# Expert products in plain fp32, half-tile weights in two buffers loaded a round ahead, passes in the order of their numbers

## The chip, the cores and the metric

The kernel runs on one core of one Trainium2 chip. The metric is the device time of one execution in microseconds (us); lower is better. The engines are TensorE (PE: matrix products and transposes), VectorE (DVE), ScalarE (ACT), GpSimd (POOL) and SyncE (SP). SP and POOL mostly start transfers here: SP's go through a hardware queue (q1), POOL's through a software queue (q0).

## The reference, cut to what matters

The program is one inference step of a two-layer backbone (model width 1024). 640 tokens (128 context, 512 latent) pass in each layer through a norm, an input projection, two kinds of attention, an output projection, and then a mixture of experts, which is the part that the change touches:

```python
def moe(h, w_router, b_router, w_gate, w_up, w_down):      # 16 experts in 4 groups, D_EXPERT = 256
    ...                                                    # top-1 group, then top-2 experts inside it
    for e in range(N_EXPERTS):
        hid = jax.nn.silu(h @ w_gate[e]) * (h @ w_up[e])
        out = out + combine[..., e:e + 1] * (hid @ w_down[e])
    return out
```

Each token goes to two experts, so there are 1280 rows of expert work in a layer. All data are float32. An expert's gate and up weights are 1024 x 512 numbers (2.10 MB), its down weights 256 x 1024 (1.05 MB).

## The kernel before, in words

The expert stage runs as 18 passes per layer (`MOE_TILES`). There are ten **full tiles** (`("full", j)`, 128 rows of one expert) and eight **pairs** (`("pair", q)`, two half tiles of 64 rows, each of an expert of its own). The list `SCHED` sets the order: before, full 0, pair 0, full 1, pair 1, ..., full 7, pair 7, full 8, full 9. How many half tiles are in use depends on the routing; the indices of unused ones lie out of bounds, so their gathers move nothing, but their products are still computed.

The code is written by hand per engine, and every engine works strictly in its own order:

- **PE**, pass n: `gate_up(n)` (gate and up products), `x_transposes(n+1)` (needs the gathered rows `xg` of the next pass), `down(n-1)` (down products of the pass before), `hid_transposes(n)`. In pass 0 it also runs `slot_weights()`, small products from which DVE makes `row_i` and `w_slot`, then signals `ws_ready`.
- **ACT and DVE** copy the transposed rows out of PSUM (`xT`), compute silu and the product `hid`, copy `hidT`, and scale the result into `ysb` (`ys`).
- **SP** loads the weights of full tiles in six units of 512 KB each (`weights(j, units)`: units 0 to 3 gate and up, 4 and 5 down). Full tiles alternate between two sets of six slots, and the slot must have been used by full tile j-2.
- **POOL** starts the indirect transfers: `rows(n)` gathers the rows of pass n (`xg`, two buffers), `pair_gate_up(q)` gathers the gate and up weights of a pair (2 x 2.10 MB), `pair_down(q)` its down weights (4 x 0.52 MB), and `store_rows(n)` scatters the results to `ye_d`. A pair has one buffer (`pair_gu`, `pair_dn`), so `pair_gate_up(q)` waits for the gate and up products of pair q-1, and `pair_down(q)` for its down products.

Two ways of multiplying are in use. Pairs and full tile 0's gate and up products are plain fp32 (`pe.matmul` on `raw` and `xT`; PE shows two records for each). All other products of full tiles are split: ACT writes `hi` (`moe_hi`), DVE writes `lo` (`moe_lo`), the same is done to `xT` and `hidT`, and `pass3` issues three products for each one. Full tiles 1 to 9 do this for gate and up, all ten for down.

Of the kernel before, what the change touches and what calls it, by code (L numbers as in the profile page):

```python
# [66 lines left out]
SCHED = []  # L67
for _j in range(N_FULL):
    SCHED += [("full", _j)] + [("pair", i) for i in PAIRS[_j:_j + 1]]
assert len(SCHED) == MOE_TILES  # L70
IS_FULL = [kind == "full" for kind, _ in SCHED]
IS_PLAIN = [not full or n == 0 for n, full in enumerate(IS_FULL)]
N_SPLIT_BEFORE = [n - sum(IS_PLAIN[:n]) for n in range(MOE_TILES)]
# [7 lines left out]
for _n in range(MOE_TILES):  # L81
    if _n + 1 < MOE_TILES and IS_FULL[_n + 1]:
        SPLITS += [("e", SCHED[_n + 1][1], k) for k in range(4)]
    if IS_FULL[_n]:
        SPLITS += [("e", SCHED[_n][1], k) for k in range(4, MU)]
# [51 lines left out]
def program(nc, w_stream, w_gu, w_dn, x_in, c_cols, params, b_mod2, vecs, g_norm2, da_kc, da_vc, na_kc, na_vc, na_bias,  # L137
# [3 lines left out]
    with ctx:  # L141
# [18 lines left out]
        raw, lo, hi = [], [], []  # L160
        for s in range(SLOTS):
            off = top[0]
            raw.append(at(f"raw{s}", [P, 2, 512], F32))
            lo.append(nc.alloc_sbuf_tensor_at(f"lo{s}", [P, 2, 512], F32R, offset=off))
            hi.append(at(f"hi{s}", [P, 2, 512], F32R))
# [14 lines left out]
        xT_hi = in_lo("xT_hi", [P, KC, P], F32R, 0)  # L180
        xT_lo = in_lo("xT_lo", [P, KC, P], F32R, 4)
# [4 lines left out]
        hidT_hi = in_lo("hidT_hi", [P, 2, P], F32R, 18)  # L186
        hidT_lo = in_lo("hidT_lo", [P, 2, P], F32R, 19)
# [135 lines left out]
        for s, (place, kb, kb_hi) in enumerate([(at, 28, 32), (at, 40, 44), (at, 48, 52), (at, 36, 56), (in_hi, 0, 4),  # L323
                                                (in_hi, 8, 12)]):
            raw.append(place(f"raw{SLOTS + s}", [P, 2, 512], F32, kb=kb))
            lo.append(place(f"lo{SLOTS + s}", [P, 2, 512], F32R, kb=kb))
            hi.append(place(f"hi{SLOTS + s}", [P, 2, 512], F32R, kb=kb_hi))
        pair_gu = [at("pair_gu0", [P, KC * 512], F32, 60), at("pair_gu1", [P, KC * 512], F32, 76)]
        pair_dn = [[at("dn_a0", [P, D], F32, 20), at("dn_a1", [P, D], F32, 24)],
                   [in_hi("dn_b0", [P, D], F32, 16), dn_b1]]  # L330
# [32 lines left out]
        gu_loaded = Signal("pair_gu_loaded", 2 * N_PAIR, 0, 16)  # L363
        dn_loaded = Signal("pair_dn_loaded", 4 * N_PAIR, 0, 16)
# [104 lines left out]
        xt_lo = Signal("xt_lo", 2 * (N_FULL - 1))  # L469
# [4 lines left out]
        ht_lo = Signal("ht_lo", N_FULL)  # L474
# [12 lines left out]

        def msplit(e, k):
            return SPLIT_NO["e", e, k]
# [62 lines left out]
        def _(sp):  # L552
# [9 lines left out]
            for l in range(DEPTH):  # L562
# [61 lines left out]
                def weights(j, units):  # L624
                    e = sp.value_load(etab[0:1, j:j + 1], min_val=0, max_val=N_EXP - 1)
                    for k in units:
                        w = mslot(j, k)
                        sp.wait_ge(used[w].sem, used[w].at(l, mload(j, k) - 1))
                        src = gu_rows[l, e, :, k * D:(k + 1) * D] if k < 4 else dn_rows[l, k - 4, e]
                        sp.dma_start(raw[w][:], src.rearrange("p (a b) -> p a b", b=512)).then_inc(loaded[w].sem, 16)  # L630
# [5 lines left out]
                if l + 1 < DEPTH:  # L636
                    for b in (1, 2):
                        sp.wait_ge(h_used[b].sem, h_used[b].at(l, 1))
# [16 lines left out]
        def _(po):  # L655
# [17 lines left out]
            for l in range(DEPTH):  # L673
# [104 lines left out]
                def pair_gate_up(q):  # L778
                    if q >= 1:
                        po.wait_ge(gu_used.sem, gu_used.at(l, q - 1))  # L780
                    for h in range(2):
                        c = 2 * PAIRS[q] + h
                        po.indirect_dma_start(pair_gu[h][:], None, w_gu, bass.IndirectOffsetOnAxis(eidx[:, 0, c:c + 1], 0),
                                              bounds_check=(l + 1) * N_EXP * P - 1, oob_is_err=False
                                              ).then_inc(gu_loaded.sem, 16)

                def pair_down(q):
                    if q >= 1:
                        po.wait_ge(dn_used.sem, dn_used.at(l, q - 1))
                    for k in range(2):  # L790
                        for h in range(2):
                            c = 2 * PAIRS[q] + h
                            po.indirect_dma_start(pair_dn[h][k][:], None, w_dn,
                                                  bass.IndirectOffsetOnAxis(eidx[:, 1 + k, c:c + 1], 0),
                                                  bounds_check=(2 * l + k + 1) * N_EXP * P - 1, oob_is_err=False
                                                  ).then_inc(dn_loaded.sem, 16)
# [11 lines left out]
                def store_rows(n):  # L808
                    po.wait_ge(y_act.sem, y_act.at(l, n))
                    po.wait_ge(y_dve.sem, y_dve.at(l, n))  # L810
                    if n == 0:
                        po.wait_ge(ws_ready.sem, ws_ready.at(l, 0))
                    po.indirect_dma_start(ye_d, bass.IndirectOffsetOnAxis(row_i[:, XD_COL[n]:XD_COL[n] + 1], 0),  # L813
                                          ysb[n % 2][:], None, bounds_check=2 * NT * P - 1,
                                          oob_is_err=False).then_inc(y_stored[n % 2].sem, 16)
# [1534 lines left out]
```

## Time and profile before

| | us |
|---|---|
| median of 3 runs (1748.35 to 1754.57) | 1750.34 |
| the profiled execution, its own time | 1751.04 |
| its span in the trace | 1749.3 |
| expert stage, layer 0, first product to end of the last | 621.23 to 871.4 |
| expert stage, layer 1, first product to end of the last | 1487.32 to 1718.1 |

The median and the span are the same program; all times in a trace are counted from the start of the span. The two expert stages are 481 us of it.

### The profile page before, as it was taken

To read this page: it belongs to the slowest core of one execution; us is meant where nothing else is said; L and a number is where in the kernel's file an instruction comes from. 1 tells how busy PE (TensorE), PEld (TensorE's weight loads), DVE (VectorE), ACT (ScalarE), POOL (GpSimd) and SP (SyncE) were. 2 spreads that over 40 slices of the span, in tenths; PEclk is the share of its full clock that TensorE was granted. 3 is DMA by queue.
4 is the path that set the end of the run, shared out by engine and by line. 5 is a ranking of instruction groups with operands and counts; after the bars stand their busy time and mean duration, and the time that the engine had idled before them with its cause. 6 is when DMAs were issued, how large, how long until landed. Compare 5 with 4: busy or idle time off the path is not lost.

```text
span 1749.3 us, 21782 instructions
## 1 busy us (share of the span) xinstructions
PE 1560.0 (89%) x8212; PEld 1120.2 (64%) x8212; DVE 922.4 (53%) x1747; ACT 715.0 (41%) x1351; POOL 292.4 (17%) x325
## 2 busy tenths in 40 slices
PE   4999999999999885789868999999999998669992
PEld 2777777777877642345546777767778787335551
DVE  2476656346565632435665756643565565243565
ACT  4544553355422222424644355525453222233551
POOL 1000000011100023345300000001111001244540
PEclk9999999999999987989979999999999998889996
DMA  9531225434636497985534512353446433978645
GB/s 347 207 126 46 73 88 178 148 112 154 216 122 255 153 359 271 374 355 197 192 151 162 199 55 73 115 182 126 127 139 217 147 118 146 381 281 320 200 144 224
DMA packets 90648, 327.06 MB, mean 187 GB/s; under 512 B 20768, under 2 KB 20832, under 8 KB 87856
## 3 DMA queue, kind: packets, MB, share of 16 engines
q1 hardware_dynamic: 50832, 185.10, 29.6%
q0 software_dynamic: 39568, 137.96, 21.3%
q10 hardware_dynamic: 144, 2.62, 0.4%
q8 instruction: 65, 1.06, 0.3%
q14 instruction: 39, 0.32, 0.1%
HBM read 345.98 MB, written 42.11 MB: 222 GB/s over the span
## 4 chain that ended last, share of the span: by engine, by line
PE 78%; DMA 8%; DVE 5%; issue 5%; POOL 2%; ACT 2%; SPq 1%; POOLq 0%; DVEq 0%; ACTq 0%
PE ps L1840 17%; PE ps L1842 17%; PE ps L1841 17%; PE ps L1832 5%; PE ps L2169 5%; DMA pair_gu<-w_gu,eidx 3%; DMA xg<-h_d,inv_i 3%; PE ps L2210 3%; PE ps L1992 2%; PE ps L1974 2%; PE ps L1799 2%; PE ps L2052 2%; PE ps L2153 2%; PE ps L2026 1%; PE ps L2100 1%
## 5 line engine op out<-in xcount | busy, mean ns | idle before, releaser
L1840 PE MATMUL ps<-hi,hT_hi 128*128 128x512 f32 x960 | 394.4, 411 | 5.5 <-ACT o_a L1055 3.0
L1842 PE MATMUL ps<-hi,hT_lo 128*128 128x512 f32 x960 | 378.3, 394 | 0.0
L1841 PE MATMUL ps<-lo,hT_hi 128*128 128x512 f32 x960 | 377.7, 393 | 0.0
L1192 DVE TENSOR_TENSOR lo<-raw,hi 128x1024 fp32r<-128x1024 f32 x218 | 258.3, 1221 | 106.4 <-ACT hi L852 104.6
L852 ACT ACTIVATE hi<-raw 128x1024 fp32r<-128x1024 f32 x218 | 218.9, 1054 | 135.1 <-DMA raw<-w_stream 135.1
L1840 PEld LDWEIGHTS ps<-hi,hT_hi 128*128 128x128 f32 x960 | 182.9, 191 | 63.5 <-issue 19.4
L1842 PEld LDWEIGHTS ps<-hi,hT_lo 128*128 128x128 f32 x960 | 182.2, 190 | 40.2
L1841 PEld LDWEIGHTS ps<-lo,hT_hi 128*128 128x128 f32 x960 | 183.3, 191 | 32.8
L2169 PE MATMUL ps<-pair_gu,xT 128*64 128x512 f32 x512 | 121.2, 628 | 25.6 <-DMA pair_gu<-w_gu,eidx 25.6
L2169 PEld LDWEIGHTS ps<-pair_gu,xT 128*64 128x64 f32 x512 | 38.4, 145 | 97.4 <-issue 97.4
L2210 PE MATMUL ps<-dn_a,hidT 128*64 128x512 f32 x128 | 61.6, 626 | 37.3 <-issue 37.3
L1713 DVE TENSOR_TENSOR hid<-ps,silu_g 128x256 f32<-128x256 f32 x36 | 15.3, 424 | 141.6 <-ACT silu_g L1143 119.2
L1032 ACT ACTIVATE e_da<-ps,neg_m 128x640 f32<-128x640 f32 (+1 forms) x80 | 55.9, 704 | 72.5 <-DVE neg_m L1451 72.4
L1451 DVE TENSOR_REDUCE neg_m<-ps 128x1 f32<-128x640 f32 (+1 forms) x80 | 53.7, 713 | 57.6 <-PE ps L1981 38.2
L1143 ACT ACTIVATE silu_g<-ps 128x256 f32<-128x256 f32 x36 | 13.8, 383 | 153.6 <-PE ps L2169 60.8
L813 POOL DMA_INDIRECT ye_d<-ysb,row_i x36 | 39.7, 1103 | 195.7 <-DVE ysb L1687 178.2
L1307 DVE TENSOR_REDUCE ssum<-sq 128x8 f32<-128x512 f32 x40 | 27.3, 685 | 81.2 <-ACT stg L949 81.2
L1134 ACT ACTIVATE ysb<-ps,w_slot 128x512 f32<-128x512 f32 x36 | 24.8, 688 | 109.0 <-PE ps L2210 69.2
L948 ACT ACTIVATE sq<-ps 128x512 f32<-128x512 f32 x40 | 23.9, 598 | 107.9 <-PE ps L1842 107.9
L1687 DVE TENSOR_SCALAR ysb<-ps,w_slot 128x512 f32<-128x512 f32 x36 | 27.0, 750 | 73.1 <-PE ps L2210 50.5
L888 ACT ACTIVATE pT_na<-ps 128x384 f32<-128x384 f32 (+1 forms) x80 | 31.8, 446 | 76.8 <-PE ps L1832 76.8
L1748 PE MATMUL ps<-rope_c,ident 128*128 128x256 f32 x184 | 51.7, 432 | 12.5 <-DMA y<-ye_d 12.5
(305 smaller groups left out, 2777.0 us busy)
## 6 DMA issues: line engine op xcount, KB each, us to landing
raw<-w_stream SPq DMA_DIRECT2D x112, 512.0 KB, 3.6
raw<-w_gu SPq DMA_DIRECT2D x80, 512.0 KB, 12.3
raw_m<-w_stream SPq DMA_DIRECT2D x68, 512.0 KB, 5.3
raw<-w_dn SPq DMA_DIRECT2D x40, 512.0 KB
bias_na<-na_bias POOLq DMA_DIRECT2D x32, 384.0 KB, 3.4
sg<-sg_d POOLq DMA_DIRECT2D x8, 1280.0 KB, 9.1
y<-ye_d SPq DMA_DIRECT2D x20, 512.0 KB, 7.5
raw_p<-w_stream SPq DMA_DIRECT2D x16, 512.0 KB, 15.9
```

The lines of the kernel that those rows point to most:

```text
L813: po.indirect_dma_start(ye_d, bass.IndirectOffsetOnAxis(row_i[:, XD_COL[n]:XD_COL[n] + 1], 0), ysb[n % 2][:], None, bounds_check=2 * NT * ...
L852: act.activation(hi[s][:], raw[s][:], ACT.Copy).then_inc(is_hi.sem, 1)
L1032: act.activation(e_da[:, i % 2, m, 0:nk], ps_flat[:, m * 1024:m * 1024 + nk], ACT.Exp, bias=neg_m[:, 2 * (i % 2) + m:2 * (i % 2) + m + 1], ...
L1192: dve.tensor_tensor(lo[s][:], raw[s][:], hi[s][:].bitcast(F32), ALU.subtract).then_inc(is_lo.sem, 1)
L1451: dve.tensor_reduce(neg_m[:, c:c + 1], ps_flat[:, m * 1024:m * 1024 + nk], AX.X, ALU.max, negate=True).then_inc(mx_done.sem, 1)
L1748: pe.matmul(ps[:, bank, 0:4 * HD], ident[:], rope_c[:].rearrange("p a b -> p (a b)"), start=True, stop=True)
L1832: ins = pe.transpose(ps[:, 5 + n % 2, j * P:(j + 1) * P], src, ident[:])
L1840: pe.matmul(out, w_hi, m_hi, start=first, stop=False)
L1841: pe.matmul(out, w_hi, m_lo, start=False, stop=False)
L1842: return pe.matmul(out, w_lo, m_hi, start=False, stop=last)
L2169: ins = pe.matmul(ps[cs, 0, :], xT[:, kc, cs], pair_gu[h][:, kc * 512:(kc + 1) * 512], start=(kc == 0), stop=(kc == KC - 1))
L2210: ins = pe.matmul(ps[cs, 2 + c, :], hidT[:, k, cs], pair_dn[h][k][:, c * 512:(c + 1) * 512], start=(k == 0), stop=(k == 1))
```

## The change

1. `SCHED` now is full 0, full 1, pair 0, full 2, pair 1, ..., full 7, pair 6, full 8, full 9, pair 7.
2. All products of full tiles are plain fp32. The splits by ACT and DVE in the expert stage are gone.
3. Pairs have two buffers each (`pair_gu[q % 2]`, `pair_dn[q % 2]`). The second set of slots for full tiles moves into the `hi` tiles of the six stream slots, which makes the room.
4. POOL issues `rows(1)` before the first pair's weights, and then pair 0's down weights, pair 1's gate and up weights and pair 1's down weights in one go, behind a wait on `ws_ready`. Later `pair_gate_up(q+2)` follows the products of pair q. Stores are issued an iteration later.
5. SP does not wait for `h_used` before full tile 1's weights.

```diff
-SCHED = []
-for _j in range(N_FULL):
-    SCHED += [("full", _j)] + [("pair", i) for i in PAIRS[_j:_j + 1]]
+SCHED = [("full", 0)]
+for _q in range(N_PAIR - 1):
+    SCHED += [("full", _q + 1), ("pair", PAIRS[_q])]
+SCHED += [("full", j) for j in range(N_PAIR, N_FULL)] + [("pair", PAIRS[N_PAIR - 1])]
...
+        for s in range(MU):
+            raw.append(nc.alloc_sbuf_tensor_at(f"raw{SLOTS + s}", [P, 2, 512], F32, offset=hi_off[s]))
+        pair_gu = [[at("gu_a0", [P, KC * 512], F32, 60), at("gu_b0", [P, KC * 512], F32, 76)],
+                   [at("gu_a1", [P, KC * 512], F32, 28), at("gu_b1", [P, KC * 512], F32, 44)]]
...
 # POOL
                 def pair_gate_up(q):
-                    if q >= 1:
-                        po.wait_ge(gu_used.sem, gu_used.at(l, q - 1))
+                    if q >= 2:
+                        po.wait_ge(gu_used.sem, gu_used.at(l, q - 2))
...
                 def pair_down(q):
-                    if q >= 1:
-                        po.wait_ge(dn_used.sem, dn_used.at(l, q - 1))
+                    if q >= 2:
+                        po.wait_ge(dn_used.sem, dn_used.at(l, q - 2))
...
                 rows(0)
                 if l + 1 < DEPTH:
-                    for b in (0, 2):
+                    for b in range(3):
                         po.wait_ge(h_used[b].sem, h_used[b].at(l, 1))
+                rows(1)
                 po.wait_ge(eidx_ready.sem, eidx_ready.at(l, 0))
                 pair_gate_up(0)
-                rows(1)
+                po.wait_ge(ws_ready.sem, ws_ready.at(l, 0))
+                pair_down(0)
+                pair_gate_up(1)
+                pair_down(1)
                 if l + 1 < DEPTH:
                     load_par(l + 1)
                 for n in range(MOE_TILES):
                     if n + 2 < MOE_TILES:
                         rows(n + 2)
-                    if n in PAIR_AT[:-1]:
-                        pair_gate_up(PAIR_AT.index(n) + 1)
-                    if n >= 1:
-                        store_rows(n - 1)
-                    if n == 1:
-                        pair_down(0)
-                    if n - 1 in PAIR_AT[:-1]:
-                        pair_down(PAIR_AT.index(n - 1) + 1)
...
+                    if n - 1 in PAIR_AT[:-2]:
+                        pair_gate_up(PAIR_AT.index(n - 1) + 2)
+                    if n >= 2:
+                        store_rows(n - 2)
+                    if n - 2 in PAIR_AT[:-2]:
+                        pair_down(PAIR_AT.index(n - 2) + 2)
...
 # PE, full tiles
-                            if IS_PLAIN[n]:
-                                ins = pe.matmul(ps[:, 0, :], xT[:, kc, :], raw[w][:, j, :], start=(kc == 0), stop=(kc == KC - 1))
-                            else:
-                                ins = pass3(ps[:, 0, :], xT_hi[:, kc, :], xT_lo[:, kc, :], hi[w][:, j, :], lo[w][:, j, :],
-                                            kc == 0, kc == KC - 1)
+                            ins = pe.matmul(ps[:, 0, :], xT[:, kc, :], raw[w][:, j, :], start=(kc == 0), stop=(kc == KC - 1))
...
-                                ins = pass3(ps[:, 2 + c, :], hidT_hi[:, k, :], hidT_lo[:, k, :], hi[w][:, c, :],
-                                            lo[w][:, c, :], k == 0, k == 1)
+                                ins = pe.matmul(ps[:, 2 + c, :], hidT[:, k, :], raw[w][:, c, :], start=(k == 0), stop=(k == 1))
```

The first place is POOL at the start of layer 0's expert stage. These rows of the kernel before follow the gather of `xg` for pass 0; `xg_69` and `xg_251` are the two row buffers, `pair_gu_246` and `pair_gu_247` the gate and up weights of the two halves, and `dn_a`, `dn_b` their down weights.

```order
L783 DMA pair_gu_246<-w_gu,eidx 128x4096 [waits eidx_ready,h_used2,h_used0]
L783 DMA pair_gu_247<-w_gu,eidx 128x4096
L773 DMA xg_69<-h_d,inv_i 128x1024
L662 DMA par<-params 128x642
L773 DMA xg_251<-h_d,inv_i 128x1024 [waits xt_done]
L773 DMA xg_69<-h_d,inv_i 128x1024 [waits xt_done]
L783 DMA pair_gu_246<-w_gu,eidx 128x4096 [waits pair_gu_used]
L783 DMA pair_gu_247<-w_gu,eidx 128x4096
L813 DMA ye_d<-ysb_252,row_i 1280x1024 [waits ws_ready,y_dve,y_act]
L793 DMA dn_a_248<-w_dn,eidx 128x1024
L793 DMA dn_b_250<-w_dn,eidx 128x1024
L793 DMA dn_a_249<-w_dn,eidx 128x1024
```

The gather of pass 2's rows (the second `xg_251`) stood there ahead of pair 0's down weights and of pair 1's weights.

In the changed kernel the gathers of pass 0, of pass 1 and of pair 0's gate and up weights come first, and then these rows follow; `xg_241` at the end is the gather of pass 2.

```order
L778 DMA dn_a_234<-w_dn,eidx 128x1024 [waits ws_ready]
L778 DMA dn_b_236<-w_dn,eidx 128x1024
L778 DMA dn_a_235<-w_dn,eidx 128x1024
L778 DMA dn_b_70<-w_dn,eidx 128x1024
L767 DMA gu_a_232<-w_gu,eidx 128x4096
L767 DMA gu_b_233<-w_gu,eidx 128x4096
L778 DMA dn_a_237<-w_dn,eidx 128x1024
L778 DMA dn_b_239<-w_dn,eidx 128x1024
L778 DMA dn_a_238<-w_dn,eidx 128x1024
L778 DMA dn_b_240<-w_dn,eidx 128x1024
L646 DMA par<-params 128x642
L757 DMA xg_241<-h_d,inv_i 128x1024 [waits xt_done]
```

Ten weight transfers now stand between `ws_ready` and the gather of pass 2's rows.

The second place is PE behind the gate and up products of pass 1. Before, that pass is pair 0, and full tile 0's down products are split.

```order
L2169 MATMUL ps<-pair_gu_247,xT 64x512
L2153 MATMUL ps<-ident,xg_251 128x128 [waits xg_loaded0]
L2153 MATMUL ps<-ident,xg_251 128x128 x7
L1840 MATMUL ps<-hi_63,hidT_hi 128x512 [waits w_lo,ht_lo]
L1841 MATMUL ps<-lo_62,hidT_hi 128x512
L1842 MATMUL ps<-hi_63,hidT_lo 128x512
L1840 MATMUL ps<-hi_63,hidT_hi 128x512
```

Now pass 1 is full tile 1 (`raw_227` is its last gate and up unit), and the order of the steps is as before.

```order
L2127 MATMUL ps<-raw_227,xT 128x512
L2104 MATMUL ps<-ident,xg_241 128x128 [waits xg_loaded0]
L2104 MATMUL ps<-ident,xg_241 128x128 x7
L2142 MATMUL ps<-raw_61,hidT 128x512 [waits w_loaded4,ht_act]
L2142 MATMUL ps<-raw_61,hidT 128x512
L2142 MATMUL ps<-raw_64,hidT 128x512 [waits w_loaded5]
L2142 MATMUL ps<-raw_64,hidT 128x512
L2158 MATMUL ps<-ident,hid 128x128 [waits hid_done]
L2158 MATMUL ps<-ident,hid 128x128
L2118 MATMUL ps<-gu_a_230,xT 64x512 [waits pair_gu_loaded0,hid_done,xt_act]
```

Four products stand where twelve stood, and the transposes of pass 2 (`xg_241`) are still ahead of them.

## Rows read from the trace of the kernel before

**Rows 1.** Waits of PE in layer 0's stage: total us, times, longest.

```profile
PE ps L2210 <- issue: 19.3, 1, 19.3
PE ps L2169 <- DMA pair_gu<-w_gu,eidx: 17.9, 3, 8.3
```

**Rows 2.** The same in layer 1's stage.

```profile
PE ps L2210 <- issue: 18.0, 1, 18.0
```

**Rows 3.** Windows: us, busy by engine (instructions), PEclk, DMA share, GB/s.

```profile
660.00:670.00 10.00, 0.00 (x0) 0.00 (x0) 0.00 (x0) 0.00 (x0) 0.00 (x0) 0.50 0.99 390
...
780.00:872.00 92.00, 89.64 (x427) 54.06 (x425) 50.93 (x60) 47.89 (x72) 42.11 (x35) 1.00 0.60 198
```

**Rows 4.** DMA queues, 800 to 860 us: packets, MB, share.

```profile
q0 software_dynamic: 3744, 2.02, 11.3%
```

**Rows 5.** DMA queues, 652 to 660 us.

```profile
q0 software_dynamic: 185, 2.77, 82.7%
q1 hardware_dynamic: 167, 0.62, 19.0%
```

**Rows 6.** DMA queues, 664 to 672 us.

```profile
q0 software_dynamic: 464, 1.68, 51.3%
q1 hardware_dynamic: 460, 1.67, 50.9%
```

**Rows 7.** Timeline of PE, layer 0: start, us, line, tiles, count, idle before.

```profile
621.23 7.13 PE L2182 MATMUL ps<-raw,xT 128*128 128x512 f32 x16
634.88 1.97 PE L2153 MATMUL ps<-ident,xg 128*128 128x128 f32 x8 [6.51 <-DMA xg<-h_d,inv_i]
675.81 1.08 PE L2210 MATMUL ps<-dn_a,hidT 128*64 128x512 f32 x1 [19.34 <-issue]
```

**Rows 8.** Timeline of POOL, layer 0.

```profile
646.93 0.99 POOL L783 DMA_INDIRECT pair_gu<-w_gu,eidx  x1 [8.33 <-PE ps L2169]
```

**Rows 9.** Timeline of PE, layer 1.

```profile
1487.32 7.13 PE L2182 MATMUL ps<-raw,xT 128*128 128x512 f32 x16
1497.55 1.09 PE L2153 MATMUL ps<-ident,xg 128*128 128x128 f32 x8 [3.10 <-DMA xg<-h_d,inv_i]
...
1536.62 1.08 PE L2210 MATMUL ps<-dn_a,hidT 128*64 128x512 f32 x1 [17.99 <-issue]
```

**Rows 10.** Timeline of POOL, layer 1.

```profile
1508.97 0.99 POOL L783 DMA_INDIRECT pair_gu<-w_gu,eidx  x1 [8.57 <-PE ps L2169]
```

**Rows 11.** Timeline of DVE: `w_slot`, after which it signals ws_ready, layers 0 and 1.

```profile
638.34 0.17 DVE L1719 TENSOR_SCALAR w_slot<-ps 128x18 f32<-128x18 f32 x1
...
1500.12 0.17 DVE L1719 TENSOR_SCALAR w_slot<-ps 128x18 f32<-128x18 f32 x1
```

**Rows 12.** Timeline of PE: a full tile's split down products, then its gate and up products.

```profile
689.42 0.48 PE L1840 MATMUL ps<-hi,hidT_hi 128*128 128x512 f32 x1
...
692.40 0.48 PE L1840 MATMUL ps<-hi,xT_hi 128*128 128x512 f32 x1
...
697.71 0.39 PE L1842 MATMUL ps<-hi,xT_lo 128*128 128x512 f32 x1
```

**Rows 13.** The chain that ended last: start, us, what.

```profile
675.81 5.45 PE ps L2210 x16
...
1596.59 7.02 PE ps L2169 x32
...
1617.90 7.02 PE ps L2169 x32
```

**Rows 14.** Timeline of ACT and DVE at the ends of the stages.

```profile
871.60 0.69 ACT L1134 ACTIVATE ysb<-ps,w_slot 128x512 f32<-128x512 f32 x1 [0.18 <-PE ps L1842]
...
873.16 0.74 DVE L1687 TENSOR_SCALAR ysb<-ps,w_slot 128x512 f32<-128x512 f32 x1
...
1718.16 0.69 ACT L1134 ACTIVATE ysb<-ps,w_slot 128x512 f32<-128x512 f32 x1 [3.00 <-PE ps L1842]
```

**Rows 15.** DMA queues, 696 to 780 us.

```profile
q0 software_dynamic: 4465, 23.14, 68.6%
```

More of the change, by code:

```diff
@@ L66 @@
 PAIRS = list(range(N_PAIR))
-SCHED = []
-for _j in range(N_FULL):
-    SCHED += [("full", _j)] + [("pair", i) for i in PAIRS[_j:_j + 1]]
-assert len(SCHED) == MOE_TILES
+SCHED = [("full", 0)]
+for _q in range(N_PAIR - 1):
+    SCHED += [("full", _q + 1), ("pair", PAIRS[_q])]
+SCHED += [("full", j) for j in range(N_PAIR, N_FULL)] + [("pair", PAIRS[N_PAIR - 1])]
+assert len(SCHED) == MOE_TILES and len(PAIRS) == N_PAIR
 IS_FULL = [kind == "full" for kind, _ in SCHED]
-IS_PLAIN = [not full or n == 0 for n, full in enumerate(IS_FULL)]
-N_SPLIT_BEFORE = [n - sum(IS_PLAIN[:n]) for n in range(MOE_TILES)]
 PAIR_AT = [n for n in range(MOE_TILES) if not IS_FULL[n]]
@@ L80 @@
 SPLITS = [("u", u) for u in range(NU)]
[L81 to L85, printed above, removed]
 SPLIT_NO = {key: n for n, key in enumerate(SPLITS)}
@@ L321, in program @@
                  in_junk("w_tab2", [P, 2 * NT, MOE_TILES], F16, 0.5)]
[L323 to L330, printed above, removed]
+        for s in range(MU):
+            raw.append(nc.alloc_sbuf_tensor_at(f"raw{SLOTS + s}", [P, 2, 512], F32, offset=hi_off[s]))
+        pair_gu = [[at("gu_a0", [P, KC * 512], F32, 60), at("gu_b0", [P, KC * 512], F32, 76)],
+                   [at("gu_a1", [P, KC * 512], F32, 28), at("gu_b1", [P, KC * 512], F32, 44)]]
+        pair_dn = [[[at("dn_a00", [P, D], F32, 20), at("dn_a01", [P, D], F32, 24)],
+                    [in_hi("dn_b00", [P, D], F32, 16), dn_b1]],
+                   [[in_hi(f"dn_{c}1{k}", [P, D], F32, 8 * h + 4 * k) for k in range(2)] for h, c in enumerate("ab")]]
         xg = [in_lo("xg0", [P, D], F32, 8), xg1]
@@ L362, in program @@
         used = [Signal(f"w_used{s}", W_USES[s] + FULL_USES, 0, 1, 1) for s in range(MSLOTS)]
-        gu_loaded = Signal("pair_gu_loaded", 2 * N_PAIR, 0, 16)
-        dn_loaded = Signal("pair_dn_loaded", 4 * N_PAIR, 0, 16)
+        gu_loaded = [Signal(f"pair_gu_loaded{b}", N_PAIR, 0, 16) for b in range(2)]
+        dn_loaded = [Signal(f"pair_dn_loaded{b}", 2 * N_PAIR, 0, 16) for b in range(2)]
         gu_used = Signal("pair_gu_used", N_PAIR)
@@ L1138, in _ @@
                     after = n + 1 if n + 1 < MOE_TILES else None
-                    if after is not None and IS_FULL[after]:
-                        for k in range(4):
-                            moe_hi(SCHED[after][1], k)
                     act.wait_ge(*gate_up_done(l, n))
@@ L1150, in _ @@
                     act.wait_ge(ht_done.sem, ht_done.at(l, n))
[L1151 to L1154 removed]
+                    act.activation(hidT[:], ps[:, 7, 0:2 * P].rearrange("p (a b) -> p a b", b=P), ACT.Copy).then_inc(ht_act.sem, 1)
                     if after is None and l + 1 < DEPTH:
@@ L1708, in _ @@
                     nxt = n + 1 if n + 1 < MOE_TILES else None
-                    if nxt is not None and IS_FULL[nxt]:
-                        for k in range(4):
-                            moe_lo(SCHED[nxt][1], k)
                     dve.wait_ge(silu_done.sem, silu_done.at(l, n))
                     dve.tensor_tensor(hid[:], ps[:, 0, D_EXP:2 * D_EXP], silu_g[:], ALU.mult).then_inc(hid_done.sem, 1)
-                    if nxt is not None and not IS_PLAIN[nxt]:
-                        x_lo(nxt)
                     if n == 0:
@@ L2197, in down @@
                         pe.wait_ge(y_dve.sem, y_dve.at(l, n - 1))
+                    q = PAIR_AT.index(n) if kind == "pair" else None
                     for k in range(2):
```

99 lines of the change are left out of this document (30 added, 69 removed).

## The prediction

> **What bounds the kernel now.** I first read the waits of PE inside the two expert stages, since nothing outside them is edited. In layer 0 PE stood 19.3 us before pair 0's down products and 17.9 us in three waits for pair weights [rows 1]; in layer 1 the first of these is 18.0 us [rows 2]. Then I asked from windows what the queues did meanwhile: in the middle of the long wait the engines moved 390 GB/s and PE's granted clock was 0.50, while from 780 us on PE is busy 89.64 of 92 us at clock 1.00 with only 198 GB/s moved [rows 3]. So each stage has two parts: a start bound by transfers, and a rest bound by PE. The cause of the turn is that late pairs carry nothing: from 800 to 860 us three pairs' gathers were issued, but POOL's queue moved 2.02 MB in all [rows 4], where one pair in use has 6.29 MB (2 x 2.10 and 4 x 0.52).
>
> How the two queues share is what the rest hangs on. From 652 to 660 us, with a pair's gate and up weights in POOL's queue, that queue moved 2.77 MB (346 GB/s) and SP's 0.62 MB (78 GB/s) [rows 5]; from 664 to 672 us, with down weights, 1.68 and 1.67 MB (210 and 209 GB/s) [rows 6]. POOL's queue serves in order: the gather for pass 1, behind pair 0's weights, kept PE waiting 6.51 us [rows 7] in layer 0 and 3.10 us in layer 1 [rows 9].
>
> **The products.** Full tile 0's 16 plain records take 7.13 us [rows 7]; without the overhang of the last one, 7.0 us. The split gate and up products of a full tile run from 692.40 to about 698.0, 5.6 us; split down products from 689.42 to 692.26 (0.14 us before the next gate and up), 2.85 us [rows 12]. Plain down products are 8 records at 7.0/16 us, 3.5 us. So the edit costs PE 1.4 us per gate and up and 0.7 us per down. A round of pair and full tile, now 21.3 us (1596.59 to 1617.90) [rows 13], becomes 23.4 us. Removing the splits frees ACT and DVE, which PE did not wait for in these rounds: nothing gained there.
>
> **The start, layer 0.** Passes 0 and 1 no longer need the gather to wait behind a pair, so the transposes of pass 1 run 6.5 us earlier, and 0.9 us shorter at full clock (1.97 us before [rows 7], 1.09 us in [rows 9]'s case); w_slot, done at 638.5 [rows 11], comes at about 631.2. Only then does POOL start its burst: 2.10 MB down, 4.19 MB gate and up, 2.10 MB down, the parameters (0.33 MB), and behind these the rows of pass 2. PE runs full tile 1's gate and up products, ends them near 640, and stands at the transposes of pass 2, with full tile 0's down products, ready to run, queued behind them. That is the new wait. Its end: down 2.10/0.210 = 10.0 us; gate and up 4.19/0.346 = 12.1 us; second down between 5.1 us (alone at the sum of both queues, 415 GB/s) and 10.0 us (shared), taken as 8.6 us, because SP by then has full tile 3's units queued too, but runs dry before the end; parameters and rows 2.5 us. For start and landing I take what is left of the same path before: from the issue of pair 1's gate and up weights at 646.93 [rows 8] to pair 0's down products at 675.81 [rows 7] are 28.9 us, less 12.1, 10.0 and 1.0 us for the store between: 5.8 us; layer 1, 1508.97 [rows 10] to 1536.62 [rows 9], 27.65 us, leaves 4.3 us. Layer 0 with 5.1 us: 631.2 + 10.0 + 12.1 + 8.6 + 2.5 + 5.1 = 669.5.
>
> **The start, layer 1.** w_slot at 1500.3 [rows 11] comes 3.1 us earlier [rows 9], 1497.2. There are no parameters, so 1.0 us for the rows: 1497.2 + 10.0 + 12.1 + 8.6 + 1.0 + 4.3 = 1533.2.
>
> **From there to the end.** Pass 2's transposes 0.9 us, full tile 0's down products 3.5, hidT 0.3; eight rounds of 23.4 = 187.2, less 0.9 (the last pass has no next); the last down products with their wait 4.5: 195.5 us. After the 19.3 us wait the down products took 5.45 us [rows 13] instead of 3.5; for one longer wait I take 2.3 us. Full prefetch now has time: pair 2's gate and up weights are issued some 12 us after the wait ends and needed about 39 us later, so I see only 1.0 us of late waits, in layer 0. Ends: 669.5 + 195.5 + 2.3 + 1.0 = 868.3 and 1533.2 + 197.8 = 1731.0. Before, the ends were 871.4 and 1718.1 (ACT's ysb follows at 871.60 and 1718.16 [rows 14]). Differences: -3.1 and +12.9 us. DVE's last ysb started at 873.16, 1.6 us after ACT's [rows 14], held up by the next layer's splits behind hidT's; without hidT_lo I count 1.0 us less, and 0.6 us for last stores that move no rows. Sum: -3.1 + 12.9 - 1.6 = +8.2 us. On the profiled execution (1751.04, 0.7 us above the median of the three) this gives 1759.2, for the median 1758.5.
>
> The layers differ because layer 0 loses more to transfers before, and the plain products cost both the same: 9 x 1.4 + 10 x 0.7 = 19.6 us.
>
> **One rule against the row.** The row says that POOL's queue gave pair weights and down weights together 6.29 MB in 22.1 us, 285 GB/s, with SP's queue beside it [rows 5, 6]. The Trainium skill, DMA: Bandwidth & Descriptors, section Anatomy of one DMA (SWDGE), fits a software-queue transfer as 2.0 us plus bytes at 436 GB/s. By it, as an estimate, the 8.6 MB burst would be through in about 22 us, and the wait some 11 us shorter in each layer. By this case's rows that speed is shared with SP; the trace disagrees with the fit while both queues work.
>
> **Rivals.** (a) *The burst gets the whole rate.* If SP's loads finish early, POOL's queue takes all 415 GB/s: 9.2/0.415 = 22.2 us in place of 33.2, 8.65/0.415 = 20.8 in place of 31.7, so 11 us less in each layer and about 1736.6. This side decides for faster, from a burst above some 340 GB/s on (6.8 us less per layer). For it: the total does reach 390 GB/s [rows 3]. Against: nothing in the change slows SP, and it has three tiles of weights queued. (b) *The wait ends a little sooner*, second down weights at 5.1 us each, and SP's queue shorter: 3.5 us less per layer, 1751.5, no measurable change. For it: full tile 2's down units cannot be loaded until full tile 0's down products have run. (c) *Transfers bind later too.* From 696 to 780 us POOL's queue moved 23.14 MB [rows 15], 275 GB/s; a round with a pair in use wants about 7.0 MB, 25.4 us, over the 23.4 us of PE, and every gather of rows stands behind a pair's weights. If three rounds in layer 0 and two in layer 1 lose 2 us each, 1768.5. Against: half the stage is then free of weights, and the second buffers give slack first. (d) *No stall at pass 2*, if gathers of rows could overtake weights: each stage would be PE-bound, 23 us and more off each, near 1705; the 6.51 us wait speaks against it.
>
> **How the numbers follow.** Chances: forecast case 0.47, (a) 0.15, (b) 0.19, (c) 0.16, (d) 0.03. A difference under 0.3% (5.3 us) cannot be told from no change. Slower by more: the forecast nearly whole and (c), less what each sheds into the middle, 0.59; same: (b) and those edges, 0.22; faster: (a), (d) and a little, 0.19. The range goes from (a)'s upper part, 1738, to beyond (c) with a burst at the slowest bounds, 1776; the likeliest case alone spans 1752 to 1767.
>
> **What would show it.** Right: one wait of 26 to 34 us per layer at the transposes of pass 2, ended by xg; no wait above 3 us for pair weights after it; rounds of 23.4 us; full tiles' products in 16 and 8 plain records. Wrong: the wait under 20 us (a), further waits for xg or pair weights in the rounds after (c), rounds away from 23.4 us, or ACT and DVE's release shortening something outside the rounds.

## The result and the profile after

The changed kernel takes 1761.04 us (median of 10 runs, 1756.23 to 1764.46), the kernel before 1749.14 us (10 runs beside them, 1745.77 to 1755.52). The ratio is 1.0062, with a 95% interval of 1.0045 to 1.0078: slower by 11.9 us. The forecast was 1758.5 us. One execution of the changed kernel was profiled; its span is 1757.8 us, 8.5 us over that of before.

The page's first part, busy time by engine, shows what was removed. VectorE (DVE) was at 922.4 us and ACT at 715.0 us before; both lost more than 100 us. PE gained 22 us of busy time (1560.0 before) with 224 records fewer:

```profile
PE 1582.4 (90%) x7988; PEld 1071.4 (61%) x7988; DVE 760.7 (43%) x1579; ACT 609.8 (35%) x1239; POOL 260.9 (15%) x325
```

PE's waits in layer 0's expert stage (us in total, times, longest), which answer to [rows 1]:

```profile
PE ps L2104 <- DMA xg<-h_d,inv_i: 37.3, 4, 31.7
PE ps L2127 <- DMA raw<-w_gu: 0.9, 2, 0.5
```

and the same in layer 1's stage, which answer to [rows 2]:

```profile
PE ps L2104 <- DMA xg<-h_d,inv_i: 30.4, 1, 30.4
```

No wait for a pair's weights is left in either layer. In their place stands one wait per layer for the gathered rows of pass 2, longer than any before. The timeline of PE (start, us, line, tiles, count, idle before) has it behind full tile 1's gate and up products; it answers to [rows 7]:

```profile
621.70 7.13 PE L2127 MATMUL ps<-raw,xT 128*128 128x512 f32 x16
...
634.26 5.42 PE L2127 MATMUL ps<-raw,xT 128*128 128x512 f32 x12 [0.51 <-DMA raw<-w_gu]
671.42 1.97 PE L2104 MATMUL ps<-ident,xg 128*128 128x128 f32 x8 [31.75 <-DMA xg<-h_d,inv_i]
673.18 4.52 PE L2142 MATMUL ps<-raw,hidT 128*128 128x512 f32 x8
```

PE stands still from about 639.7 to 671.42 us. The eight products at 673.18 us are full tile 0's down products: their weights were long there, and they waited only because they come behind the transposes. What POOL did in that time stands in its own timeline:

```profile
631.79 0.99 POOL L778 DMA_INDIRECT dn_a<-w_dn,eidx  x1 [13.22 <-DVE w_slot L1678]
...
643.44 0.99 POOL L778 DMA_INDIRECT dn_b<-w_dn,eidx  x1 [0.30 <-issue]
644.43 0.61 POOL L646 DMA_DIRECT2D par<-params  x1
645.34 1.02 POOL L757 DMA_INDIRECT xg<-h_d,inv_i  x1 [0.30 <-issue]
```

The gather that PE wants was issued at 645.34 us and ended PE's wait 26.1 us later. The queues were full the whole time, as the window over the wait (us, busy by engine, PEclk, DMA share, GB/s) and the two queues from 645 to 669 us show:

```profile
640.00:671.00 31.00, 0.00 (x0) 0.00 (x0) 0.42 (x1) 0.10 (x1) 6.14 (x7) 0.57 0.99 406
```

```profile
q0 software_dynamic: 1117, 7.17, 72.2%
q1 hardware_dynamic: 800, 2.87, 29.7%
```

POOL's queue moved 7.17 MB in these 24 us, 299 GB/s; the gather of 0.52 MB is at the end of it. These are pair 1's weights, the parameters and the rows, for which the forecast's terms are 12.1, 8.6 and 2.5 us, together 23.2 us.

In layer 1, beside [rows 9]:

```profile
1483.42 7.13 PE L2127 MATMUL ps<-raw,xT 128*128 128x512 f32 x16
...
1529.95 1.97 PE L2104 MATMUL ps<-ident,xg 128*128 128x128 f32 x8 [30.39 <-DMA xg<-h_d,inv_i]
1531.71 5.34 PE L2142 MATMUL ps<-raw,hidT 128*128 128x512 f32 x8
```

Behind these waits PE is nearly always busy, but at longer products. In layer 0 two further waits for rows of over 1 us appear late:

```profile
756.22 1.09 PE L2104 MATMUL ps<-ident,xg 128*128 128x128 f32 x8 [1.10 <-DMA xg<-h_d,inv_i]
771.71 1.97 PE L2104 MATMUL ps<-ident,xg 128*128 128x128 f32 x8 [3.88 <-DMA xg<-h_d,inv_i]
```

The windows beside [rows 3] show the change from a part with full queues to one without:

```profile
690.00:780.00 90.00, 85.02 (x322) 35.76 (x322) 8.41 (x15) 17.27 (x37) 32.37 (x33) 0.96 0.99 399
780.00:869.00 89.00, 89.00 (x345) 37.65 (x342) 8.65 (x15) 17.57 (x37) 30.18 (x31) 1.00 0.50 169
```

The last `ysb` of each stage, beside [rows 14], starts on ACT at 876.50 us in layer 0 and at 1727.80 us in layer 1. I measure a stage from its first gate and up product to this, and call what lies between the two stages the middle:

| | stage, layer 0 | middle | stage, layer 1 |
|---|---|---|---|
| before | 250.4 | 615.7 | 230.8 |
| after | 254.8 | 606.9 | 244.4 |
| difference | +4.4 | -8.8 | +13.6 |

With 0.5 us ahead of the first stage and 1.1 us less behind the last, these make the 8.5 us between the two spans.

### The profile page after: what moved, and what is told of

The parts are those of the page before. It is cut to its first block, busy times and chain, and to the rows that moved or that the text cites. A ratio compares the mean times of both kernels' runs of the same rounds, so it can differ in the third digit from the quotient of the medians.

```text
span 1757.8 us, 21083 instructions
## 1 busy us (share of the span) xinstructions
PE 1582.4 (90%) x7988; PEld 1071.4 (61%) x7988; DVE 760.7 (43%) x1579; ACT 609.8 (35%) x1239; POOL 260.9 (15%) x325
## 4 chain that ended last, share of the span: by engine, by line
PE 82%; DMA 8%; DVE 5%; issue 2%; ACT 2%; POOL 1%; SPq 1%; POOLq 0%; ACTq 0%; DVEq 0%
PE ps L1791 14%; PE ps L1793 14%; PE ps L1792 14%; PE ps L2127 7%; PE ps L2118 6%; PE ps L1783 5%; DMA xg<-h_d,inv_i 5%; PE ps L2142 4%; PE ps L2150 3%; PE ps L1943 2%; PE ps L1925 2%; PE ps L2104 2%; PE ps L1750 2%; PE ps L2003 2%; PE ps L1699 1%
## 5 line engine op out<-in xcount | busy, mean ns | idle before, releaser
L1791 PEld LDWEIGHTS ps<-hi,hT_hi 128*128 128x128 f32 x960 | 181.3, 189 | 63.3 <-issue 19.4
L837 ACT ACTIVATE hi<-raw 128x1024 fp32r<-128x1024 f32 x106 | 108.5, 1054 | 135.4 <-DMA raw<-w_stream 135.4
L1166 DVE TENSOR_TENSOR lo<-raw,hi 128x1024 fp32r<-128x1024 f32 x106 | 127.5, 1220 | 61.6 <-ACT hi L837 61.4
L2127 PE MATMUL ps<-raw,xT 128*128 128x512 f32 x320 | 141.2, 593 | 0.9 <-DMA raw<-w_gu 0.9
L2118 PE MATMUL ps<-gu_a,xT 128*64 128x512 f32 x256 | 113.3, 595 | 0.0
L2118 PE MATMUL ps<-gu_b,xT 128*64 128x512 f32 x256 | 113.3, 595 | 0.0
L2104 PE MATMUL ps<-ident,xg 128*128 128x128 f32 x288 | 41.0, 288 | 67.7 <-DMA xg<-h_d,inv_i 67.7
L2127 PEld LDWEIGHTS ps<-raw,xT 128*128 128x128 f32 x320 | 59.1, 190 | 69.0 <-issue 66.4
L2104 PEld LDWEIGHTS ps<-ident,xg 128*128 128x128 f32 x288 | 34.4, 147 | 91.0 <-DMA xg<-h_d,inv_i 71.4
L1105 ACT ACTIVATE xT<-ps 128x512 f32<-128x512 f32 x72 | 39.4, 594 | 117.7 <-PE ps L2104 115.1
L2142 PE MATMUL ps<-raw,hidT 128*128 128x512 f32 x160 | 74.8, 612 | 0.0
```

Source lines behind the costliest of these rows:

```text
L837: act.activation(hi[s][:], raw[s][:], ACT.Copy).then_inc(is_hi.sem, 1)
L1166: dve.tensor_tensor(lo[s][:], raw[s][:], hi[s][:].bitcast(F32), ALU.subtract).then_inc(is_lo.sem, 1)
L1791: pe.matmul(out, w_hi, m_hi, start=first, stop=False)
L2104: ins = pe.transpose(ps[:, 5 + j, q * P:(q + 1) * P], xg[n % 2][:, c * P:(c + 1) * P], ident[:])
L2118: ins = pe.matmul(ps[cs, 0, :], xT[:, kc, cs], pair_gu[q % 2][h][:, kc * 512:(kc + 1) * 512], start=(kc == 0), stop=(kc == KC - 1))
L2127: ins = pe.matmul(ps[:, 0, :], xT[:, kc, :], raw[w][:, j, :], start=(kc == 0), stop=(kc == KC - 1))
```

## The experiments

The theory to test: the longest wait comes from where the gather of pass 2's rows stands in POOL's queue, behind 8.4 MB of weights; it has nothing to do with the products or the second buffers. Beside it the plain products cost up to 19.6 us a layer, less what they fill of waits. The rivals are that PE's wait is only the sum of bytes that the start of a stage needs, whatever their order, and that the products cost their whole price or nothing. The kernel before ran beside each set of experiments; its medians there were 1750.17, 1749.77 and 1748.82 us.

### Rows ahead of the burst

The changed kernel, with the gathers of passes 2 and 3 issued before the weights:

```diff
                 pair_gate_up(0)
+                rows(2)
+                rows(3)
                 po.wait_ge(ws_ready.sem, ws_ready.at(l, 0))
                 pair_down(0)
...
-                    if n + 2 < MOE_TILES:
+                    if 2 <= n and n + 2 < MOE_TILES:
```

> The changed kernel, but the gathers of the rows of passes 2 and 3 are issued right behind pair 0's gate and up weights, ahead of the burst. My theory (pass 2's rows wait only because they stand behind the burst in POOL's queue): the 31.7 us wait (layer 0) and the 30.4 us wait (layer 1) go, and a wait of 8 to 11 us appears at the transposes of pass 4, whose rows are now the first behind the burst; the kernel takes about 1728 us, 33 us less than the changed kernel. Rival (bytes: the same weights must come in anyway, so the wait only moves to pair weights or to pass 4 whole): a wait of 25 us or more stays, and the time is above 1750 us.

Measured: 1723.88 us (1722.04 to 1727.84), ratio to before 0.9842 (0.9825 to 0.9859), so 37.2 us below the changed kernel for the order of two gathers. The stages are 235.4 and 225.6 us. The 31.75 us wait is gone; the longest that is left stands before the transposes of pass 4, whose gather is now the first one behind the burst (PE's waits in layer 0, then its timeline):

```profile
PE ps L2106 <- DMA xg<-h_d,inv_i: 17.7, 5, 10.3
```

```profile
676.67 1.97 PE L2106 MATMUL ps<-ident,xg 128*128 128x128 f32 x8 [10.31 <-DMA xg<-h_d,inv_i]
```

The burst is the same as in the changed kernel; PE now has two more passes of work to do while it comes in. The rival's wait of 25 us or more did not come: the place in the queue is the cause, not the sum of the bytes. The run doesn't say how much of the wait the bytes of the burst make, and how much its ten issues and the wait for `ws_ready` ahead of them, since the gathers now stand ahead of all three.

### The second down weights behind the rows

A half step: only pair 1's down weights (2.1 MB) move behind the gathers of passes 2 and 3.

```diff
                 pair_gate_up(1)
+                rows(2)
+                rows(3)
                 pair_down(1)
...
-                    if n + 2 < MOE_TILES:
+                    if 2 <= n and n + 2 < MOE_TILES:
```

> The changed kernel, with the gathers of passes 2 and 3 issued between pair 1's gate and up weights and pair 1's down weights, so that only the second 2.10 MB of the burst stands behind them. My theory (the wait is the sum of what stands ahead in POOL's queue): both waits at pass 2's rows become shorter by what the second down weights took, 8 to 10 us, to 21 to 24 us, nothing new appears, and the time is about 1743 us. Rival (the wait is set by POOL issuing twelve transfers, 1.3 us each, or by the wait on ws_ready): the waits shrink by no more than the 5 us of four issues, above 1750 us.

Measured: 1746.92 us (1739.12 to 1750.75, 10 runs), ratio 0.9978 (0.9963 to 0.9993), 14.1 us below the changed kernel. PE's longest wait in layer 0 fell from 31.7 to 20.3 us, that in layer 1 from 30.4 to 23.9:

```profile
PE ps L2106 <- DMA xg<-h_d,inv_i: 25.5, 4, 20.3
```

I had expected 21 to 24 us of wait and 1743 us. The waits fell by 11.4 and 6.5 us for the 2.1 MB, on both sides of the 8.6 us that the prediction took for these weights; in layer 0 the parameters (0.33 MB) moved behind the gather too. Four issues less are worth 5.2 us, so the 6.5 us of layer 1 do not by themselves exclude the rival. POOL's timeline there does:

```profile
1496.93 0.99 POOL L757 DMA_INDIRECT xg<-h_d,inv_i  x1 [0.30 <-issue]
```

PE's wait ended at 1519.17 us, 22.2 us after this issue. The time lies behind the issue, in the queue.

### Also the rows of pass 4

The first experiment left a wait for pass 4's rows, so this one issues them ahead of the second down weights.

```diff
                 pair_gate_up(0)
+                rows(2)
+                rows(3)
                 po.wait_ge(ws_ready.sem, ws_ready.at(l, 0))
                 pair_down(0)
                 pair_gate_up(1)
+                rows(4)
                 pair_down(1)
...
-                    if n + 2 < MOE_TILES:
+                    if 3 <= n and n + 2 < MOE_TILES:
```

> The run with rows 2 and 3 ahead of the burst, and pass 4's rows placed between pair 1's gate and up weights and its down weights. My theory: the waits of 10.3 and 11.4 us at pass 4's rows go in both layers (its rows land near 34 us after the stage's start, before they are needed at 42); layer 1 gains all of it with the low clock behind it, 12 to 13 us, layer 0 only part, 3 to 8 us, because its later rounds with pairs in use are bound by transfers; about 1706 us. Rival (transfers bind the start in both layers): other waits take its place, 1718 us or more.

Measured: 1725.08 us (1722.0 to 1728.37), ratio 0.985 (0.9828 to 0.9871): no gain over the first experiment, where I had expected 18 us. The rival held. The single waits of 10.3 and 11.4 us went, and smaller ones came in their place (the second and third of these lines lie outside the stage, and were 9.4 and 5.4 us in the first experiment):

```profile
PE ps L2107 <- DMA xg<-h_d,inv_i: 15.2, 7, 5.3
PE ps L1702 <- DMA y<-ye_d: 9.5, 1, 9.5
PE ps L2095 <- DVE one_p L1635: 5.4, 2, 5.0
PE ps L2130 <- DMA raw<-w_gu: 2.5, 3, 1.4
```

In layer 0 seven waits for rows make 15.2 us, and three for weights 2.5 us; the stages are 235.9 and 224.6 us, as in the first experiment (235.4 and 225.6). From 640 to 760 us the queues moved 415 GB/s on the mean in both runs, as full as they ever were, so the same bytes bind this part in both orders, and moving one more gather only moved the wait. In layer 1, where the theory had a gain of 12 to 13 us, the stage is 1.0 us shorter; from 1495 to 1560 us the means are 418 and 420 GB/s.

### The products alone

The kernel before, with all products plain and its order and its single pair buffer kept (the switch for the gate and up products, and PE's down products; ACT's and DVE's splits are dropped as in the change):

```diff
-IS_PLAIN = [not full or n == 0 for n, full in enumerate(IS_FULL)]
+IS_PLAIN = [True] * MOE_TILES
...
-                                ins = pass3(ps[:, 2 + c, :], hidT_hi[:, k, :], hidT_lo[:, k, :], hi[w][:, c, :],
-                                            lo[w][:, c, :], k == 0, k == 1)
+                                ins = pe.matmul(ps[:, 2 + c, :], hidT[:, k, :], raw[w][:, c, :], start=(k == 0), stop=(k == 1))
```

> The kernel before with only one part of the change: all expert products plain fp32, and no splits by ScalarE and VectorE; buffers, order of passes and transfers as before. My theory (plain products cost TensorE 1.4 us per gate and up and 0.7 us per down, hidden where transfers bind): rounds of 23.4 us in the PE-bound part, 10 to 11 us more in layer 0 and 14 to 15 us more in layer 1, about 1774 us. Rival 1 (never hidden): 39 us more, about 1788 us. Rival 2 (the splits were in the way, so their loss pays for it): 1749 us or less.

Measured: 1759.8 us (1754.14 to 1766.33, 8 runs), ratio 1.0051 (1.0038 to 1.0064). I had expected 1774, 14 us more; the two rivals (1788 us, and 1749 us or less) are excluded. The rounds did grow to 23.39 us, but the stages grew by only 7.3 and 12.0 us, not 19.6 (this profiled execution was the longest of its runs, so the parts of it are upper values). PE's waits in layer 0 shrank, from the 19.3 and 17.9 us of [rows 1]:

```profile
PE ps L2186 <- issue: 16.3, 1, 16.3
PE ps L2146 <- DMA pair_gu<-w_gu,eidx: 11.7, 3, 6.5
```

So in the part of a stage that transfers bind, longer products fill waits. The whole change is 1761.0 us, this part of it alone 1759.8: the rest of the change, taken together, was worth nothing that shows.

### The price of the products with the starts mended

To see what the kernel before could do, I first moved one issue in it: pair 0's down weights ahead of pair 1's gate and up weights. That removes the 19.3 and 18.0 us of [rows 1, 2] without any second buffer.

```diff
+                    if n == 0:
+                        po.wait_ge(ws_ready.sem, ws_ready.at(l, 0))
+                        pair_down(0)
                     if n in PAIR_AT[:-1]:
                         pair_gate_up(PAIR_AT.index(n) + 1)
...
-                    if n == 1:
-                        pair_down(0)
```

> The kernel before, split products and single buffers, with one step moved: pair 0's down weights are issued as soon as ws_ready is signalled, ahead of pair 1's gate and up weights. My theory (the long wait of the kernel before was an order of the queue, not a lack of buffers): the 19.3 and 18.0 us waits at the down products go, 5 to 9 us of waits for pair 1's gate and up weights appear instead, and the time is about 1722 us, 28 us less than before. Rival (single buffers are the cause, so the wait only moves): 1745 us or more.

Measured: 1717.13 us (1709.96 to 1720.26), ratio 0.9816 (0.9794 to 0.9838), 5 us below what I had expected. The long waits at the down products are gone, and waits of 6.0 and 6.1 us for pair 1's gate and up weights stand in their place, as the theory has it; the rival is excluded. Then `rows(1)` ahead of `pair_gate_up(0)` as well, as the change has it:

```diff
                 rows(0)
...
+                rows(1)
                 po.wait_ge(eidx_ready.sem, eidx_ready.at(l, 0))
                 pair_gate_up(0)
-                rows(1)
```

> The same, and the gather of pass 1's rows issued ahead of pair 0's gate and up weights. My theory: the waits of 6.5 and 3.1 us at pass 1's rows go, but pair 0's weights are wanted at once and bring 1.5 to 3 us back; 2 to 5 us less than the run beside it, about 1718 us. Rival (pass 1 then simply waits for its weights as long as it waited for its rows): no difference to the run beside it.

Measured: 1711.98 us (1708.59 to 1717.05), ratio 0.979 (0.976 to 0.982). This is the lowest median of all, 37 us below the kernel before and 49 us below the changed one, with split products and one pair buffer. The second step itself is not clear of noise: 5.2 us between the medians of four runs each, whose ranges and intervals overlap, so its rival (no difference) is not excluded. The stages are 229.2 and 213.2 us, 2.5 and 1.0 us shorter than with the first step alone. At last the same kernel with all products plain (the edits of the two diffs above together with the plain products):

> The kernel before with pair 0's down weights issued ahead of pair 1's gate and up weights, and the rows of pass 1 ahead of pair 0's weights (1712.0 us with split products), and now with all products plain. It prices the plain products in an order whose starts are no longer bound by one long wait. PE's own work grows by 19.6 us a layer. Theory: in the transfer-bound start the longer products only fill waits (the same edit in the order of before made the two stages 7.3 and 12.0 us longer where the work grew by 19.6), so here too some 8 us in layer 0 and 12 in layer 1: about 1731 us, waits for pair weights in layer 0 falling from 22.7 us to about 12 and in layer 1 from 11.2 to about 5. Rival 1: the waits are fixed in length and the full 39 us show: about 1751. Rival 2: the products cost next to nothing in the whole of layer 0: about 1722, as the changed kernel with its rows issued first (1723.9).

Measured: 1725.6 us (1723.45 to 1728.67), ratio 0.9861 (0.9829 to 0.9892). The stages are 240.1 and 222.7 us, 10.9 and 9.5 us more than with split products. The medians differ by 13.6 us only; the profiled execution with split products was among the shortest of its runs, this one among the longest. In layer 0 the waits for pair weights fell from 22.7 to 17.6 us (expected 12). In layer 1 they fell from 11.2 us to

```profile
PE ps L2147 <- DMA pair_gu<-w_gu,eidx: 8.2, 3, 6.9
```

and those for rows (4.0 us) and for `hidT_lo` (1.3 us) went altogether, so 8.3 of the 19.6 us were filled waits and 11.3 were to be seen, near the 9.5 measured. The size lies between the theory and the second rival, and excludes the first (39 us). With its start mended in this way, the old order with one buffer (1725.6) and the new order with two (1723.9, the first experiment) cannot be told apart: the intervals of their ratios overlap.

### Without pair weights

Here the indices of the pairs' weights are out of bounds, so the gathers are issued but move nothing: of pairs 2 to 7 in layer 0, and of all in layer 1. The products are computed on whatever lies in the buffers; the kernels leave out these loads. It was done to the kernel before and to the changed one, in one run each.

```diff
-                    ins = TS(eidx[:, i, :], h_tab, float(2 * NT * P + first * N_EXP * P), None, ALU.add)
+                    if l == 0:
+                        TS(eidx[:, i, 0:4], h_tab[:, 0:4], float(2 * NT * P + first * N_EXP * P), None, ALU.add)
+                        ins = TS(eidx[:, i, 4:N_HALF], h_tab[:, 4:N_HALF], float(65536), None, ALU.add)
+                    else:
+                        ins = TS(eidx[:, i, :], h_tab, float(65536), None, ALU.add)
```

> The kernel before, with pair weights left out: indices out of bounds for pairs 2 to 7 in layer 0 and for all pairs in layer 1, so that these gathers move nothing; all products still run, on whatever lies in the buffers. My theory: in layer 1 the three waits (31.8 us) and the low clock behind them go, the stage shrinks from 230.8 to about 195 us; rounds stay at 21.3 us. If rounds change, something other than PE set them.

> The changed kernel with pair weights left out in the same way. My theory: the wait for pass 2's rows in layer 1 (30.4 us) is gone, because the burst is empty, and the stage takes about 212 us in place of 244.4, so about 17 to 20 us more than the kernel before without these weights: the bare price of the plain products. Rival (the wait is for the small slot_weights products or another step of the start): a wait above 5 us stays in layer 1.

Measured: 1699.84 us for the kernel before and 1738.44 us for the changed one, a difference of 38.6 us. Rounds are 21.3 and 23.4 us as expected, but the stages of layer 1 are longer than I had expected: 203.3 for about 195, and 224.7 for about 212. In the kernel before, 5.7 us of wait stay at pair 0's down products and 1.7 us at a gather of rows. In the changed kernel a wait for pass 2's rows stays though no weights lie in the queue, which is the sign that I had given for the rival (another step of the start). PE's timeline in layer 1, and POOL's:

```profile
1509.14 1.97 PE L2108 MATMUL ps<-ident,xg 128*128 128x128 f32 x8 [11.04 <-DMA xg<-h_d,inv_i]
```

```profile
1492.04 0.99 POOL L778 DMA_INDIRECT dn_a<-w_dn,eidx  x1 [14.45 <-DVE w_slot L1682]
1493.34 0.99 POOL L778 DMA_INDIRECT dn_b<-w_dn,eidx  x1 [0.30 <-issue]
...
1505.01 0.99 POOL L757 DMA_INDIRECT xg<-h_d,inv_i  x1 [0.30 <-issue]
```

Ten issues at 1.3 us each put the gather of rows 13.0 us behind `w_slot`, empty or not. PE's wait ended 4.1 us after the gather's issue here, and 23.5 us after it in the changed kernel. So of the 30.4 us in the changed kernel 11.0 would be there without the burst's bytes, by POOL's issuing behind `w_slot`, and only the 19.4 us beyond are the bytes. That part of my account was missing: I had counted the wait as bytes alone.

## Why the prediction was right, and where it was right by luck

**The mechanism.** One wait per layer at the transposes of pass 2, ended by `xg`, of 26 to 34 us was forecast; it is 31.75 and 30.39 us. No wait for pair weights follows it, rounds are 23.4 us, and full tiles show 16 and 8 plain records. That the place in POOL's queue makes the wait is shown by moving two gathers (-37.2 us), and by moving 2.1 MB (-11.4 and -6.5 us of wait).

**The burst's rate.** For the last 7.1 MB the forecast's terms make 23.2 us, 308 GB/s; 299 GB/s was measured over 24 us. The wait's end was forecast at 669.5 and came at 671.4 us, with a start 0.5 us later; in layer 1 it was to come 45.9 us after the first product and came after 46.5. Rival (a), with the whole 415 GB/s for the burst, did not occur: SP's queue took its part, 2.87 MB in the same 24 us (120 GB/s). The software-queue fit of the Trainium skill (DMA: Bandwidth & Descriptors, Anatomy of one DMA (SWDGE): 2.0 us plus bytes at 436 GB/s) did not hold beside a loaded hardware queue; the trace of after, with 299 GB/s, bears this out as that of before did. The sum hit the total though it misnamed a part: POOL's issuing runs beside the transfers, and 11.0 of the 30.4 us would be there without them.

Some slips stand in the prediction's sums, all small. The rest of layer 1's old path is 27.65 - 12.1 - 10.0 - 1.0 = 4.55 us, not 4.3. The rows alone are 0.52 MB in 1.0 us, above any rate in [rows 3 to 6]; at the 346 GB/s used for layer 0 they take 1.5 us. With both, layer 1's wait would end 46.6 us after the first product, and 46.5 was measured. Layer 0 was given 5.1 us of start and landing where its own path has 5.8; with 5.8 the end is 670.2. And 415 GB/s stands in no row: [rows 5, 6] add up to 424 and 419.

**The rest of layer 1's stage** was forecast at 197.8 us from the wait to the last product; from 1529.95 us to 1727.6, ACT's `ysb` less its 0.2 us, it is 197.7. The stage is 244.4 us where the forecast makes 243.7.

**The rest of layer 0's stage** is where a term was mis-sized. The last product was forecast at 868.3 us and ended near 876.3, 8.0 us later: 1.9 from the end of the wait (0.5 of them the start), 4.0 from late waits (5.0 us in place of "1.0 us of late waits, in layer 0"), 2.1 that are left, for more products at the low clock behind the waits (in layer 0 PE's mean granted clock is 0.96 from 690 to 780 us, with the late waits in it). The late waits are of rival (c)'s kind, in two passes of layer 0 and none of layer 1: gathers of rows stand behind pair weights while the queues run at 399 GB/s. "I see only 1.0 us of late waits" is the step that was mis-sized here, by 4 us.

**The middle** with the tail was forecast at -1.6 us and measured at -9.9 us (-8.8 and -1.1), and these 8.3 us made up for layer 0's 8.0: the total was hit by luck. With layer 0 as it came and the middle as forecast, the same sum gives 1766.5 us. I had seen two parts: DVE's earlier `ysb` and a last pass without rows. PE's wait for `y<-ye_d` fell from 12.5 to 9.4 us, 3.1 us; with the products alone plain it is 10.6 us, so 1.9 of these come with the end of the splits. The rest shows in the clock. Windows of before, from 10 us after the last `ysb` on:

```profile
881.60:911.60 30.00, 20.38 (x78) 15.88 (x79) 21.01 (x39) 13.89 (x26) 0.00 (x0) 0.78 0.49 199
911.60:971.60 60.00, 55.15 (x239) 42.59 (x238) 39.81 (x82) 26.91 (x47) 1.94 (x3) 0.92 0.42 154
```

and of after, at the same distance:

```profile
886.50:916.50 30.00, 22.69 (x95) 17.88 (x94) 24.80 (x47) 17.79 (x35) 0.00 (x0) 0.88 0.38 156
916.50:976.50 60.00, 55.15 (x260) 41.72 (x259) 38.95 (x79) 27.36 (x47) 1.94 (x3) 0.97 0.47 175
```

PE's mean granted clock is 0.78 and 0.92 before, 0.88 and 0.97 after. The missing share, 0.10 x 30 + 0.05 x 60 = 6.0 us, is an upper estimate, since PE also waits in these windows and a low clock costs nothing then. What was gained shows at the same step of DVE in both kernels, 68.5 us after the last `ysb` before and 61.5 us after:

```profile
940.07 0.69 DVE L1307 TENSOR_REDUCE ssum<-sq 128x8 f32<-128x512 f32 x1 [3.14 <-ACT stg L949]
```

```profile
938.01 0.69 DVE L1281 TENSOR_REDUCE ssum<-sq 128x8 f32<-128x512 f32 x1 [2.18 <-ACT stg L935]
```

So 7.0 of the 8.8 us are gained by there: 3.1 by the wait, and 3.9 while the clock differs. The low stretches are not the work of the split products: in the two kernels with mended starts that keep them, the middle is 609.0 and 611.3 us. Nor do they belong to the changed kernel's code between the stages: four experiments have that code and the same wait for `y` (9.4 or 9.5 us), and their middles are 611.3 (rows first, and without pair weights), 611.5 and 612.7 us, where the changed kernel has 606.9. At the same distance from the last `ysb` their granted clock is 0.86 and 0.94 in the first experiment and 0.78 and 0.94 in the half step. Why the low stretches are longer in one kernel than in another (long too in the kernel before with its pair weights taken away, 615.5 us) stays open.

**The products.** 23.4 us per round came as forecast, as 1.4 and 0.7 us per tile make it. What they cost in the whole is less than 2 x 19.6 us wherever transfers bind the start: in the stages 19.3 us in the order of before and 20.4 us with the starts mended, by the medians 10.7 us (1759.8 against 1749.1) and 13.6 us. The stage figures are upper ones: the profiled executions with plain products are 6.5 and 3.1 us above their medians, the one with split products and a mended start 3.2 us below its own. Where hardly any weights come, the two orders differ by 38.6 us; in layer 1 by 21.4 us, of which 3.6 are a longer wait, so 17.8 us of the 19.6 are to be seen. The forecast has this in the end of the wait, which does not move with the products.

**The parts of the change**, by medians, from before to after: plain products alone +10.7 us (1749.1 to 1759.8); the order of the passes, two buffers and early issue of the weights, with the gathers of rows kept ahead of them, -35.9 us (to 1723.9); the weights put ahead of `rows(2)` and `rows(3)`, +37.2 us (to 1761.0). The second of these parts can be had without the second buffers: the old order with one issue and `rows(1)` moved is at 1725.6 us with plain products. Not tried was the changed kernel with split products, since its slots lie where the split tiles were.

## What to carry to other kernels

Before weights are loaded further ahead, look at what shares the queue with them and is wanted sooner: a queue that serves in order, as POOL's did here, turns every prefetch into a delay of the small gather behind it, and the engine's own order then holds up work whose data are there. The fix for a wait may be one line in the order of issues: one issue moved in the kernel before won 33 us with no buffer added, and two gathers moved in the changed kernel won 37 us. The price of slower products is to be read only where nothing else binds; in a stretch bound by transfers they fill waits: of 39 us nominal, 19 and 20 showed in the stages and 11 and 14 in the medians.

## What the runs showed of the hardware that was not expected

- An indirect gather whose indices are all out of bounds moves nothing but costs POOL as long to issue as a full one, 1.3 us from start to start (1492.04 to 1493.34 us). Ten of them kept PE waiting 11.0 us.
- With POOL's queue and SP's both full the total held at 406 GB/s over 31 us. The two queues moved nearly the same number of packets, so their shares went with the size of a packet: 185 packets with 2.77 MB beside 167 with 0.62 MB where gate and up weights lay in POOL's queue [rows 5], 464 with 1.68 MB beside 460 with 1.67 MB where down weights did [rows 6]; and after the change 117 with 1.65 MB beside 114 with 0.43 MB (650 to 655 us), 284 with 1.03 MB beside 280 with 1.02 MB (660 to 665 us).
- Over the wait the granted clock was 0.57 on the mean, and PE came out of it slow. The first eight down products then took 4.52 us in layer 0 and 5.34 us in layer 1, where the same eight take 3.60 us at full clock (at 1545.14 us). Between the layers the time differed by 4 to 6 us between kernels whose code there is the same: 606.9 us in the changed kernel, 611.3 to 612.7 us in the four experiments made from it, with a lower granted clock behind the stage in the two for which it is given above.
